# Context key products of block 3 spread over the gaps of the two norms ahead of its input projection, two tiles to a bank

**Trace summary.** The page is one execution under the profiler, slowest core; times in us unless marked ns, Lnnn a source line. Parts: engine busy times, 40 slices in busy tenths (PEclk is TensorE's granted clock), DMA queues, the critical chain, the costliest instruction groups (busy, mean ns, idle before and its releaser), DMA issues.

```text
span 2667.8 us, 34125 instructions
## 1 busy us (share of the span) xinstructions
PE 2515.5 (94%) x14650; PEld 1688.6 (63%) x14650; DVE 1261.0 (47%) x1979; ACT 732.5 (27%) x1165; POOL 157.8 (6%) x102
## 2 busy tenths in 40 slices
PE   8989999999999998999999998998999979999997
PEld 4446677788885445677788886776888643344332
DVE  5964446533345975255533436474666331211212
ACT  2253242322222144243422323425222131011101
POOL 0000000000000000000000000630234010000000
PEclk9999999999999999999999999999999989999999
DMA  4334212223323224321333323112000329999997
GB/s 157 91 127 158 95 48 79 78 78 108 102 84 108 59 95 164 104 79 52 107 85 97 100 86 107 58 63 95 3 3 3 127 92 405 421 421 421 421 421 303
DMA packets 243389, 380.60 MB, mean 143 GB/s; under 512 B 21769, under 2 KB 182822, under 8 KB 218534
## 3 DMA queue, kind: packets, MB, share of 16 engines
q1 hardware_dynamic: 242876, 378.08, 39.5%
q10 hardware_dynamic: 362, 0.33, 0.0%
HBM read 376.28 MB, written 2.10 MB: 142 GB/s over the span
## 4 chain that ended last, share of the span: by engine, by line
PE 79%; DVE 9%; DMA 7%; ACT 4%; issue 1%; SPq 0%; DVEq 0%; ACTq 0%
PE banks L1055 33%; PE banks L990 10%; PE banks L1892 8%; PE banks L1453 3%; PE banks L1606 3%; PE banks L1038 2%; DMA arena<-in_w_gate 2%; PE banks L1736 2%; DMA ring<-in_w_gate 2%; PE banks L1094 1%; PE banks L1329 1%; PE banks L1042 1%; PE banks L1303 1%; DMA ring<-in_w_down 1%; DMA arena<-in_w_up 1%
## 5 line engine op out<-in xcount | busy, mean ns | idle before, releaser
L2155 ACT ACTIVATE w_hi<-ring 128x2048 fp32r<-128x2048 f32 (+1 forms) x100 | 174.6, 1746 | 424.1 <-PE banks L1055 424.1
L2660 DVE TENSOR_TENSOR w_lo<-ring,w_hi 128x2048 fp32r<-128x2048 f32 (+1 forms) x96 | 198.6, 2069 | 146.8 <-ACT w_hi L2155 145.5
L1055 PE MATMUL banks<-ffn_x_hi,w_hi 128*128 128x512 f32 x640 | 249.0, 389 | 0.0
L1055 PE MATMUL banks<-ffn_x_lo,w_hi 128*128 128x512 f32 x640 | 249.0, 389 | 0.0
L1055 PE MATMUL banks<-ffn_x_hi,w_lo 128*128 128x512 f32 x640 | 249.0, 389 | 0.0
L2784 DVE SCALAR_TENSOR_TENSOR arena<-arena,taps 128x512 f32<-128x512 f32 x240 | 166.1, 747 | 2.5
L2997 DVE TENSOR_TENSOR squares<-gates,banks 128x512 f32<-128x512 f32 x44 | 30.3, 688 | 275.7 <-PE banks L1055 262.5
L990 PE MATMUL banks<-xT,ring 128*128 128x512 f32 x320 | 139.1, 594 | 0.5 <-ACT taps L2031 0.5
L1055 PE MATMUL banks<-ffn_hidden_hi,w_hi 128*128 128x512 f32 x352 | 138.4, 393 | 0.0
L1055 PE MATMUL banks<-ffn_hidden_hi,w_lo 128*128 128x512 f32 x352 | 137.1, 389 | 0.0
L1055 PE MATMUL banks<-ffn_hidden_lo,w_hi 128*128 128x512 f32 x352 | 137.0, 389 | 0.0
(11 more groups left out here) (472 smaller groups left out, 4467.8 us busy)
## 6 DMA issues: line engine op xcount, KB each, us to landing
ring<-in_ffn_w_in SPq DMA_DIRECT2D x88, 512.0 KB, 5.1
ring<-in_w_down SPq DMA_DIRECT2D x30, 1024.0 KB, 24.7
arena<-in_w_gate SPq DMA_DIRECT2D x29, 1024.0 KB, 24.6
arena<-in_w_up SPq DMA_DIRECT2D x29, 1024.0 KB, 23.9
ring<-in_w_gate SPq DMA_DIRECT2D x26, 1024.0 KB, 23.6
ring<-in_w_up SPq DMA_DIRECT2D x26, 1024.0 KB, 24.3
arena<-in_w_down SPq DMA_DIRECT2D x26, 1024.0 KB, 26.0
ring<-in_w_mod SPq DMA_DIRECT2D x24, 1024.0 KB, 7.4
```

The lines of the kernel that those rows point to most:

```text
L1055: mm = pe.matmul(bank[:, :], weights(wp, k), rhs(rp, k), start=(k == 0 and wp == rp), stop=(k == n - 1 and wp == 1))
L2155: nc.scalar.activation(hi[:, 0:m], raw[n % 2][:, 0:m], ACT.Copy).then_inc(f_hi.sem, 1)
L2660: ins = V.tensor_tensor(lo[:, 0:m], raw[n % 2][:, 0:m], hi[:, 0:m].bitcast(F32), ALU.subtract)
```

**Starting point.**

| what | value |
|---|---|
| time, median of 3 runs | 2670.91 us (2669.94 to 2672.64) |
| profiled execution | 2669.64 us, span 2667.8 us |
| TensorE busy | 94% of the span |
| VectorE, ScalarE, GpSimd busy | 47%, 27%, 6% |
| TensorE's share of the chain that ended last | 79% |
| mean granted TensorE clock | 0.98 |
| TensorE idle ahead of the layer norm's second spread, which starts at 1657.69 us | 1.64 us |
| issue of the load of the key weights (2 transfers of 1 MB) | 1645.81 us |
| DMA share from 1652 to 1654 us, from 1654 to 1656 us | 0.43, 0.00 |
| four convolution steps of the first key tile start | 1720.90 us |

**Task.**

```python
x = layer_norm(ALPHA * x + y, ln3_g[l], ln3_b[l])          # end of the first block, last layer
...
hz = modulate(rmsnorm(z, norm1[l]), csh1, csc1)            # (256, 1024)
ctx_st = context_states(hz, w_in[l], conv_w[l], a_log[l], dt_bias[l], (zero, zero))
h = modulate(rmsnorm(x, norm1[l]), sh1, sc1)               # (512, 1024)
y, _ = token_mixer(h, *mix_w, ctx_st, rows)

def context_states(h, w_in, conv_w, a_log, dt_bias, s0):
    proj = h @ w_in[:, DN_WIDTH:STATE_COLS]                # keys, values, gates of the context
    (k, v), log_a, beta = deltanet_inputs(proj[..., :2 * DN_WIDTH], proj[..., 2 * DN_WIDTH:],
                                          conv_w[:, DN_WIDTH:], a_log, dt_bias)
    _, states = bidir_delta(None, l2norm(k), v, log_a, beta, s0)
    return states
```

**Patch.** The context key products become a resumable sequence of 32 (4 tiles of 8), issued in counted pieces: 3 ahead of the second spread of the layer norm, 7 behind it, 1 behind each sum of squares of the second norm and 3 behind the last, 5 behind its spread, and the rest where group 1 begins. Tiles 0 and 1 share bank 7, tiles 2 and 3 share bank 3, where each tile had a bank of its own; the eviction reads from there. In group 2 the second context tile now waits for eviction 8 in place of 6.

```diff
+        def key_bank(t):
+            return (7, 3)[t // 2]
...
+            keys_done = [0]
+
+            def context_keys(n):
+                for i in range(keys_done[0], min(keys_done[0] + n, 4 * KT)):
+                    t, k = i // KT, i % KT
+                    if i == 0:
+                        pe.wait_ge(loaded[slot(C_IN + 1)], arrivals(C_IN + 1))
+                        pe.wait_ge(ctx_out, KT)
+                    mm = pe.matmul(ps[key_bank(t)][:, t % 2 * CTX:(t % 2 + 1) * CTX], in_raw(4 + t)[:, k, :], hz[:, k, :],
+                                   start=(k == 0), stop=(k == KT - 1))
+                    if k == KT - 1:
+                        mm.then_inc(ctx_mm, 1)
+                keys_done[0] = min(keys_done[0] + n, 4 * KT)
...
-                def norm_sums(i):
+                def norm_sums(i, between=lambda n: None):
...
                     spread(b_mean, std[:, 0:P]).then_inc(mean_bc.sem, 1)
+                    between(3)
                     pe.wait_ge(rec_ok.sem, rec_ok.at(l, i + 1))
                     spread(b_rec, std[:, 3 * P:4 * P]).then_inc(rec_bc.sem, 1)
...
-                norm_sums(2)
-                if l + 1 == DEPTH:
-
+                if l + 1 < DEPTH:
+                    norm_sums(2)
+                else:
+
+                    norm_sums(2, context_keys)
+                    context_keys(7)
                     for t in range(KT):
                         pe.wait_ge(n_sq, 4 + t + 1)
                         by_tokens(0, squares[:, t % 2, :], t == 0, t == KT - 1).then_inc(n_mm, 1)
+                        context_keys(1 if t < KT - 1 else 3)
                     pe.wait_ge(n_rec, 1)
                     spread(1, std[:, 3 * P:4 * P]).then_inc(n_mm, 1)
+                    context_keys(5)
...
-                if j in (1, 2):
+                if j == 1:
+                    context_keys(4 * KT)
+                if j == 2:
                     arrived2(c)
-                    if j == 1:
-                        pe.wait_ge(ctx_out, KT)
                     for t in range(4):
-                        if j == 2:
-                            pe.wait_ge(pj_ev, g + t - 3)
+                        pe.wait_ge(pj_ev, 8 if t == 1 else g + t - 3)
...
                         if j < 3:
-                            A1(pre[:, c % 2, S + 5:S + 5 + CTX], ps[2 * (g % 4) + 1][:, 0:CTX], ACT.Copy)
+                            bank = ps[2 * (g % 4) + 1][:, 0:CTX] if j == 2 else ps[key_bank(t)][:, t % 2 * CTX:(t % 2 + 1) * CTX]
+                            A1(pre[:, c % 2, S + 5:S + 5 + CTX], bank, ACT.Copy)
```

**Effect.** About level: a run takes 0.39% less time than it did.

With the change the kernel takes 2661.64 us (median of 6 runs, 2658.87 to 2664.02), against 2671.74 us before (6 runs, 2669.94 to 2673.70). The ratio is 0.9961, with a 95% interval of 0.9951 to 0.9972: about 10 us less, with 7.5 to 13 us inside the interval. The profiled execution took 2658.87 us, span 2657.1 us, beside 2669.64 us and 2667.8 us before. The table of engines hardly moves (TensorE 2510.9 us busy, VectorE 1264.4, ScalarE 733.1, GpSimd 159.3).

The account below looks back on a forecast made before the run. The prediction took TensorE to set the pace around the change. It summed 10.9 us of products, 2 of clock and 0 for convolutions to 12.9 us less, 2658 us, range 2651 to 2665.

Parts of the forecast that it names:

- the term for the convolutions: VectorE's convolutions beside GpSimd's pooling: more fall under it, TensorE's tile 8 wait may shrink; together 0, from -3 to +5 us.
- the clock: In the gaps of the norms, a busier TensorE should hold the clock at 1.00, worth 1 to 2.5 us.
- The main cause of the gain: In the two norms' waits before block 3's input projection: 25 key products, 10.9 us, leave TensorE's path and 7 stay.
- All pieces fit their gaps: In the norms' gaps of 0.57 to 3.34 us, pieces needing 0.44 to 3.06 us all fit, narrowly.
- both forces and their signs: Convolutions start about 12 us earlier, so more fall under GpSimd; against that, TensorE's 5.83 us tile 8 wait may shrink.
- The gain reaches the end: Later stages follow on one chain, whose events gate the expert weights, so the gain should reach the end.
- The way to the other side: Norms: clock falls, key products take twice their time, gaps overflow 5 to 6 us, ending 2674 us; no own chance given.

**Why the prediction was right, and where it was off.**

The prediction was 2658 us, with a range of 2651 to 2665 us, and the kernel took 2661.64 us, 10.1 us less than before where 12.9 us less was forecast. Of the 2.8 us between them 1.5 are the term for the convolutions and 0.4 the clock, by the trace; the rest is within what runs of one kernel differ by.

**The main cause of the gain: 25 of the 32 context key products left TensorE's busy path for time in which it waited anyway.** The prediction put this at 10.9 us, from 13.98 us for 32 products. With the gap products kept as mere filling and all 32 computed again at group 1, the first key convolution started 66.30 us after the first sum of the layer norm; with the change it starts at 55.50 us. The difference is 10.8 us, and that filled kernel took 2670.79 us, within the noise of the 2671.63 us of the kernel before.

**All pieces fit their gaps, the prediction said; all but one did.** Gaps of 0.17 to 0.35 us are left, and the first seven sums of squares still wait for ScalarE, as before. But the prediction put seven single products into gaps of 0.57 us, and the trace before has six of these: the last two sums ran without a wait between them. The seventh product pushes the last sum back, so the second norm's spread starts 19.47 us from the first sum in place of 19.23 us, a loss of 0.24 us, which the shorter spread (1.16 us in place of 2.08) more than repays.

**The clock, forecast at 1 to 2.5 us with 2 in the sum, was worth 1.64 us where group 1 begins.** Before, TensorE was busy for 2.03 us of 4 with the clock granted at 0.50 (1.2 GHz); filled, it was busy for 3.42 us of 4 at 1.00 (2.4 GHz). The Trainium skill, TensorE: Matmul & The Clock Gate, section "What's actually happening", describes two states, half and full, that follow how busy the array has been; the windows here agree. Of the 1.64 us, 0.67 stand where the projection begins and 0.97 come in its first group. In the kernel with the gap products as mere filling, the only change on this path is that TensorE stays busy, and it shows the same 1.64 us. By the end of the convolutions that kernel was 2.47 us ahead of the one before, so the clock's worth depends on where it is counted.

**The step that was mis-sized is the third term, the convolutions under GpSimd, put at 0 with -3 to +5 around it.** By the end of the convolutions it had cost 1.5 us: the gain stood at 12.44 us at the first key convolution and at 10.99 us there. Counted against the kernel with the gap products as mere filling (158.10 us from the first sum to the end of the convolutions, 149.58 us with the change) the 25 products kept 8.5 of their 10.8 us. The prediction had both forces and their signs: the wait ahead of tile 8 shrank from 5.83 to 1.86 us and that tile no longer ran slow, so that the gain grew to 19.2 us; but the convolution of tile 8 now fell under GpSimd's longest sums, as GpSimd's work ended nearly where it did before (at 1756.3 us, and at 1757.1 us before), and the low half of tile 10, made behind it, came late. TensorE waited 6.79 us and then ran that tile on the slow clock. What the prediction left out is that the wait would come back two tiles later, as the low half of a tile stands behind a convolution in VectorE's order. Two results show it: with the low halves of tiles 10 and 11 made one convolution earlier the stage, from the first sum of the layer norm to the end of the convolutions, ended 5.1 us sooner (the kernel took 2657.58 us), and with GpSimd's sums cut out the change was worth 12.46 us in the stage, in place of 10.99 us.

**The gain reaches the end.** This held: from the end of the convolutions to the end of the span the profiled runs took 854.27 us before and 854.78 us after, 0.5 us apart, while unchanged work varied by up to 2.5 us among the runs. The remaining difference between 11.0 us in the stage and 10.1 us in the medians is inside that noise, and no cause was looked for.

**The way to the other side**, a clock that falls and doubles each product's time, did not come: the clock stayed at 1.00 through both norms. It fell later, in the 6.79 us wait ahead of tile 10, as it had fallen in the 5.83 us wait ahead of tile 8 before the change.

**What to carry to other kernels.**

Independent products that fill TensorE's waits are worth their full length only if the pieces are cut to the gaps, and they can carry a second, smaller gain: here the granted clock stood at 1.00 in place of 0.50, worth 1.6 us. Count the gaps in the timeline one by one, as a merged row can hide that two instructions have none between them. Follow such a gain through the next stage tile by tile: here a wait of 5.83 us shrank to 1.86 us, which carried the gain from 12 to 19 us, and a wait of 6.79 us two tiles later took 8 us of it back; moving two small operations ahead of a slow one in VectorE's order returned 5. To value a change where runs differ by several us, count from an event just ahead of it.

**What the runs showed of the hardware.**

- With the low halves of tiles 10 and 11 made earlier, a single wait of 2.00 us of TensorE, after 17 us of unbroken work, was followed by windows with a granted clock of 0.63 and 0.52. In the waits of 5.83 us (kernel before) and 6.79 us (kernel after) it fell before they ended. A product took 0.63 to 0.76 us there in place of 0.39. A wait of 1.81 us in the same run was not followed by a lower clock.
- A VectorE step with two inputs in SBUF takes 1.05 us alone and up to 3.67 us beside GpSimd's additions, and the first step of a convolution, with one tile of data as input, 0.62 us alone and up to 3.67 us. GpSimd's 8-column additions take 0.25 us alone and 0.88 us beside VectorE's steps.
- GpSimd's pooling ran without a wait for 66.9 us before and 68.3 us after, 1.4 us longer, although VectorE's convolutions began 12.7 us earlier beside it. A convolution of four steps took 5.1 to 12.6 us beside it in the kernel before and 3.8 us alone. How long the pooling takes with VectorE idle was not measured.
